# Output-projection products beside the sample's mixers: where the 36 units stand in TensorE's order

## The chip, the cores and the metric

The kernel runs on all 8 cores of one Trainium2 chip, two dies of four cores. Its time is the device time of the slowest core, in microseconds (us); the time reported is the median of several executions. Each core has its own engines: TensorE (PE, with weight loads as PEld), VectorE (DVE), ScalarE (ACT), GpSimd (POOL) and SyncE (SP, which issues DMAs). They run their own instruction lists and meet only through semaphores.

## The reference, cut to what matters

One layer of a hybrid decoder, over a prompt of 4096 tokens and a sample batch of 8 x 8 tokens. Four mixers (A attention, B gated DeltaNet, C HGRN2, D pooling) read columns of one input projection; their outputs are joined and multiplied by `w_out`:

```
y_a, k_rows, v_rows = _mixer_attn(a_q, a_k, a_v, a_g, kv)
y_b, conv_new, sd_new = _mixer_delta(b_qkv, b_g, b_beta, b_a, ...)
y_c, sh_new = _mixer_hgrn(c_q, c_f, c_i, c_g, ...)
y_d, pool_new = _mixer_pool(d_x, d_g, ...)
y = jnp.concatenate([y_a, y_b, y_c, y_d], axis=-1) @ w_out[layer]
x = x + y
```

Each core holds 512 prompt tokens (four tiles of 128) and one sequence of the sample (8 tokens). All products are made in parts: a float32 operand is split in a high and a low part, and a product is high x high, low x high and high x low.

## The kernel before, in words

A core runs its stages one after the other: `prefix_states` (the states before its own tokens), `project_own`, `own_mixers` (B, C, D on its own 512 tokens), then `sample_mixers` (L178 on), `attend_classes` and `attend_cache` (A), and `finish`, which makes the rest of the output projection, adds it and normalises.

`sample_mixers` runs B, C and D for the sample's 8 tokens: a chain of small steps that goes from engine to engine. Names that end in `_ps` are results of PE in PSUM, which another engine copies or combines; `need` waits for one (L355), `done` announces one. The order of the instructions on each engine is written out by hand in one function `mix` per engine (PE from L483). In the order of PE: transposes and pool products, the first transposed inputs, `back_ps`, `kcT_ps`, `knT_ps`, `kbT_ps`, `qnT_ps`, `qgT_ps`, then the pair products `kk_ps` and `kq_ps` (L570), three levels of a triangular inverse (`z_ps`, `xz_ps`, `Xt_ps`, `zy_ps`), each with steps on ACT (Z), DVE (X, Y, tmp) and POOL (the couplings `Am`, `acc`), and after the last level `wT_ps`, `kg_ps`, `vn_ps`, `oB_ps`, `dSB_ps`, `oC_ps` and `dSC_ps` (L673). DVE then makes the states and the output rows (`y_ready`, L1109), which POOL stores.

Beside this chain the stage makes the partial output projection of three of the core's own tiles (`PARTIAL` = 3) over the six 128-row blocks of `w_out` that belong to B, C and D (`OUT_K` = 6). One unit is one block for one half of 512 output columns: three matmuls of 128x512 (`split_products`, L1197). There are 2 x 6 x 3 = 36 units. Units 0 to 11 are tile 0, both halves in turn block by block, so unit 2k waits for weight block k; units 12 to 23 are tile 1, first one half over all blocks, then the other; units 24 to 35 are tile 2 likewise:

```
t, m = divmod(n, 2 * OUT_K)
k, half = (m // 2, m % 2) if t == 0 else (m % OUT_K, m // OUT_K)
if t == 0:
    pe.wait_ge(w_low, k + 1)
    ...
elif k == 0:
    pe.wait_ge(partial_ready, 2 * (t - 1) + half + 1)
```

`w_low` counts the weight blocks whose low part DVE has made (`weights_low`, L904), behind the high part of ACT. Each half has one bank of PSUM (`pj`); when its six units are done, DVE's `partial_sum(t, half)` (L909) adds the bank to `sums` and sets `partial_ready`, and the next tile may use the bank. After the stage, semaphores are cleared behind a barrier of all engines, and `attend_classes` begins with `c_s`. SP issues the loads of that stage within this one (`ahead`), some of them behind `gated_ready` and four low parts.

Of the kernel before, what the change touches and what calls it, by code (L numbers as in the profile page):

```python
# [177 lines left out]
def sample_mixers(nc, io, ahead):  # L178
# [7 lines left out]
    with ExitStack() as ctx:  # L186
# [67 lines left out]
        SB = sb("SB", [D, H, SEGS, D])  # L254
# [26 lines left out]
        OUT_K = KD - LATE_K  # L281
# [138 lines left out]
        def _(pe):  # L420
# [48 lines left out]
            def products(*units):  # L469

                for n in units:
# [4 lines that stand above are left out]
                        pe.wait_ge(turned_low, 2 * PARTIAL)  # L476
                    elif k == 0:
                        pe.wait_ge(partial_ready, 2 * (t - 1) + half + 1)
                    last = split_products(nc, pj[half][:, :], [a[:, t, k, :] for a in yT], parts, k,
                                          slice(512 * half, 512 * half + 512), start=(k == 0), stop=(k == OUT_K - 1))  # L480
                    if k == OUT_K - 1:
                        last.then_inc(partial_ps, 1)

            def mix(ch):
# [49 lines left out]
                done(last, "back_ps")  # L534
                products(4, 5)

                settled()
# [3 lines left out]
                heads_to_fm(c[4], zf, "kcT_ps")  # L541
                products(6, 7)

# [7 lines left out]
                heads_to_fm(c[0], columns(qk[:, 4:8, :]), "knT_ps")  # L551
                products(8)
                settled()
                need(pe, "kb_ready", ch)
                heads_to_fm(c[1], columns(kb[:, :, :]), "kbT_ps")
                products(9)
                settled()
# [7 lines left out]
                c_level(ch, 0)  # L565
                products(10, 11)

# [5 lines left out]
                each_head(c[1], R, lambda h: knT[:, h, :], lambda h: qnT[:, h, :], "kq_ps")  # L573
                products(12)

                for k in range(NL):
# [14 lines left out]
                    else:  # L591
                        each_head(c[0], R, lambda h: Am[k % 2][:, h, :], lambda h: X[:, h, :], "z_ps")
                    products(13 + k)
                    if k == 1:
# [11 lines left out]
                    if k + 1 < NL:  # L606
                        c_level(ch, k + 1)
                products(16, 17)
                need(pe, "Y_ready", ch, NL)
# [3 lines left out]
                each_head(c[0], R, lambda h: kbg[:, h, :], lambda h: Y[:, h, :], "wT_ps", D)  # L613
                products(18)

# [6 lines left out]
                done(last, "kg_ps")  # L622
                products(19)
                pe.wait_ge(late_loads, 32)
# [8 lines left out]
                done(last, "vn_ps")  # L633
                products(20, 21)

# [7 lines left out]
                done(last, "oB_ps")  # L643
                products(22)

# [8 lines left out]
                done(last, "dSB_ps")  # L654
                products(23)

# [7 lines left out]
                done(last, "oC_ps")  # L664
                products(24, 25)

# [6 lines left out]
                done(last, "dSC_ps")  # L673
                products(*range(26, 2 * OUT_K * PARTIAL))

# [181 lines left out]
        def _(dve):  # L857
# [58 lines left out]
            def mix(ch):  # L916
# [137 lines left out]
                for b in range(SEGS):  # L1054
# [3 lines left out]
                    else:  # L1058
                        done(ins, "vCx_ready")
                partial_sum(1, 0)  # L1060
                need(dve, "vn_ps", ch)
# [17 lines left out]
                for state, egl, read, inc, banks, name in (  # L1079
# [8 lines left out]
                    for h in range(H):  # L1088
# [4 lines left out]
                        else:  # L1093
                            done(ins, name)
                    if state is SB:
                        partial_sum(1, 1)

# [10 lines left out]
                done(tt(y[:, BW:2 * BW], oBC[:, 4:8, :].rearrange("p h d -> p (h d)"), sig[:, 2, :], M),  # L1108
                     "y_ready")  # L1109
                partial_sum(2, 0)  # L1110
                partial_sum(2, 1)
# [2768 lines left out]
PARTIAL = NT - 1  # L3880
# [690 lines left out]
```

## Time and profile before

| | us |
|---|---|
| median of 3 runs | 1371.72 (1371.66 to 1376.44) |
| the profiled execution | 1378.59 |
| span of its slowest core (4) | 1376.7 |
| PE busy in that span | 1194.8 (87%) |
| DVE, ACT, POOL busy | 601.6, 463.4, 280.3 |
| mean granted clock of core 4 | 0.896 |

The profile shows one execution. "Granted clock" is the TensorE clock that the throttle lets through, as a share of 2.4 GHz: 1.00, or 0.50 for 1.2 GHz. Busy time of PE counts matmuls from start to a modelled end, so overlapping ones count once and their length is more than their distance. In a timeline, the first number is the start in us from the start of that core's span, the second the length of the group; `x8` are eight instructions in one group; what stands in brackets is PE's idle time before it and what ended it. A row of a stretch has its ends, its length, then busy us and count of instructions (x) for PE, PEld, DVE, ACT and POOL, the mean granted clock, the busy share of the DMA engines and GB/s. Each core has its own zero of time: the same step comes some microseconds earlier on one core than on another.

### The profile page before, as it was taken

To read this page: it belongs to the slowest core of one execution; us is meant where nothing else is said; L and a number is where in the kernel's file an instruction comes from. 1 tells how busy PE (TensorE), PEld (TensorE's weight loads), DVE (VectorE), ACT (ScalarE), POOL (GpSimd) and SP (SyncE) were. 2 spreads that over 40 slices of the span, in tenths; PEclk is the share of its full clock that TensorE was granted. 3 is DMA by queue.
4 is the path that set the end of the run, shared out by engine and by line. 5 is a ranking of instruction groups with operands and counts; after the bars stand their busy time and mean duration, and the time that the engine had idled before them with its cause. 6 is when DMAs were issued, how large, how long until landed. Compare 5 with 4: busy or idle time off the path is not lost. (4 is left out here: it accounts for less than half of the span.)

```text
span 1376.7 us, 46092 instructions; the slowest of 8 cores (1355.5 to 1376.7 us)
## 1 busy us (share of the span) xinstructions
PE 1194.8 (87%) x20819; PEld 1040.0 (76%) x20819; DVE 601.6 (44%) x1339; ACT 463.4 (34%) x986; POOL 280.3 (20%) x296
## 2 busy tenths in 40 slices
PE   3799999889999999999999999799785583899784
PEld 2688888879999999999999996677675563667553
DVE  3754455455355353453552410424147232637344
ACT  3643342533443334334433211412253100606321
POOL 0242144033131241231312100000032120200201
PEclk9899999999999999999999999889875555589888
DMA  8612102111202102112021123730000012724531
GB/s 214 165 38 63 34 34 64 56 42 33 62 20 79 49 34 79 39 43 70 12 79 49 37 79 111 213 118 4 7 2 6 4 48 55 263 97 127 168 93 62
DMA packets 76432, 98.05 MB, mean 71 GB/s; under 512 B 12755, under 2 KB 64185, under 8 KB 76102
## 3 DMA queue, kind: packets, MB, share of 16 engines
q1 hardware_dynamic: 72656, 89.72, 22.4%
q0 software_dynamic: 2272, 5.02, 1.0%
q8 instruction: 165, 2.70, 0.8%
q10 hardware_dynamic: 1310, 0.37, 0.1%
q14 instruction: 29, 0.24, 0.1%
HBM read 80.17 MB, written 15.48 MB: 69 GB/s over the span
## 5 line engine op out<-in xcount | busy, mean ns | idle before, releaser
L1657 PE MATMUL p_pj<-p_x_high,p_w_high 128*128 128x256 f32 x672 | 202.6, 301 | 23.9 <-DVE p_w_low L2054 23.4
L1657 PE MATMUL p_pj<-p_w_high,p_x_high 128*128 128x264 f32 (+3 forms) x704 | 220.2, 313 | 1.5 <-DVE p_w_low L2054 1.4
L1657 PE MATMUL p_pj<-p_w_low,p_x_high 128*128 128x264 f32 (+3 forms) x704 | 203.2, 289 | 0.0
L1657 PE MATMUL p_pj<-p_w_high,p_x_low 128*128 128x264 f32 (+3 forms) x704 | 202.8, 288 | 0.0
L1657 PE MATMUL p_pj<-p_x_high,p_w_low 128*128 128x256 f32 x672 | 190.6, 284 | 0.0
L1657 PE MATMUL p_pj<-p_x_low,p_w_high 128*128 128x256 f32 x672 | 190.5, 283 | 0.0
L1657 PEld LDWEIGHTS p_pj<-p_x_high,p_w_high 128*128 128x128 f32 x672 | 128.6, 191 | 27.5 <-issue 23.7
L1657 PEld LDWEIGHTS p_pj<-p_w_high,p_x_high 128*128 128x128 f32 (+1 forms) x704 | 132.3, 188 | 10.7 <-issue 1.2
L1657 PEld LDWEIGHTS p_pj<-p_w_low,p_x_high 128*128 128x128 f32 (+1 forms) x704 | 132.6, 188 | 3.4
L1657 PEld LDWEIGHTS p_pj<-p_w_high,p_x_low 128*128 128x128 f32 (+1 forms) x704 | 132.6, 188 | 2.8 <-issue 0.2
L1657 PEld LDWEIGHTS p_pj<-p_x_low,p_w_high 128*128 128x128 f32 x672 | 129.0, 192 | 0.6
L1657 PEld LDWEIGHTS p_pj<-p_x_high,p_w_low 128*128 128x128 f32 x672 | 128.8, 192 | 0.0
L2276 POOL TENSOR_TENSOR p_to_col<-p_masks,p_logs 128x512 f32<-128x512 f32 x14 | 18.0, 1289 | 370.0 <-DVE p_logs L2162 370.0
L1996 ACT ACTIVATE p_Z<-p_b 128x256 f32<-128x256 f32 x70 | 26.7, 381 | 179.5 <-PE p_b L1773 169.2
L2069 DVE TENSOR_TENSOR p_x_low<-p_x_raw,p_x_high 128x512 fp32r<-128x512 f32 (+1 forms) x68 | 47.1, 695 | 78.8 <-ACT p_x_high L1901 78.7
L2294 POOL TENSOR_TENSOR p_Am<-p_decay,p_masks 128x256 f32<-128x256 f32 x70 | 53.3, 796 | 90.9 <-DVE p_decay L2181 90.9
L2270 POOL TENSOR_TENSOR work<-work,p_cv_tap 128x512 f32<-128x512 f32 x42 | 57.6, 1371 | 3.3
L2523 PE MATMUL a_pj<-a_w_high,a_h_high 128*128 128x512 f32 (+2 forms) x128 | 49.5, 386 | 7.8 <-DVE a_w_low L2625 7.7
L2523 PE MATMUL a_pj<-a_w_low,a_h_high 128*128 128x512 f32 (+2 forms) x128 | 49.1, 384 | 0.0
L2523 PE MATMUL a_pj<-a_w_high,a_h_low 128*128 128x512 f32 (+2 forms) x128 | 49.1, 383 | 0.0
L2211 DVE TENSOR_TENSOR work<-work,p_b 128x256 f32<-128x256 f32 x56 | 23.4, 417 | 55.1 <-PE p_b L1773 54.5
L1773 PE MATMUL p_b<-work,p_Am 32*32 32x32 f32 x3584 | 42.7, 194 | 4.5 <-POOL p_Am L2294 3.8
(631 smaller groups left out, 2388.6 us busy)
## 6 DMA issues: line engine op xcount, KB each, us to landing
p_x_raw<-in_x_fm SPq DMA_DIRECT2D x32, 512.0 KB, 5.9
p_x_rows<-in_x_rows SPq DMA_DIRECT2D x16, 1024.0 KB
work<-in_w_in SPq DMA_DIRECT2D x8, 1024.0 KB, 10.9
work<-in_w_in SPq DMA_DIRECT2D x12, 512.0 KB, 7.7
att_rows<-p_rows SPq DMA_DIRECT2D x20, 256.0 KB, 2.2
wo<-in_w_out SPq DMA_DIRECT2D x6, 512.0 KB, 8.6
c_kT<-att_rows SPq DMA_DIRECT2D x10, 256.0 KB, 4.7
work<-in_x_fm SPq DMA_DIRECT2D x2, 1024.0 KB, 9.9
```

Of the source, the lines that this page charges most:

```text
L1657: last = mm(out, lhs[a], rhs[b], start=start and n == 0, stop=stop and n == 2)
L1773: last = mm(out[ps, u * width:(u + 1) * width], lhs[ps, u, :], rhs[ps, u, :], start=True, stop=True)
L1996: done(do(Z[:, :, :], by_unit(z_out), ACT.Copy), "z_ready")
L2069: done(tt(x_low[s % 2][:, ks, 0:n], x_raw[:, ks, 0:n], x_high[s % 2][:, ks, 0:n], SUB), "low_ready")
L2211: done(tt(X[:, :, :], X[:, :, :], by_unit(xz_out), SUB), "X_ready")
L2270: done(tt(out, out, cv_tap[:, :, :], A), "conv_v")
L2276: done(tt(to_col[:, :, :, :], negs.unsqueeze(2).broadcast_to([P, 2, UNITS, CHUNK]), over(logs[:, 3, :], CHUNK).unsqueeze(1).broadcast_to([ ...
L2294: done(tt(Am[:, k, :, :], At[:, 0, :, :], units(level[k]), M), "am_ready")
L2523: last = nc.tensor.matmul(out, lhs, rhs, start=(k == 0 and a == b == 0), stop=(k == KD - 1 and a == 1))
```

## The change

Units move in PE's list, and two sums in DVE's. Nothing is added or removed. Before, after the first four units, one to three units stood behind most steps of the mixers. After, tile 0 stands in three groups of four: 0 to 3 as before, 4 to 7 behind the transposes of `kcT_ps`, 8 to 11 behind the first decay product `c_level(ch, 0)` and ahead of `kk_ps`. All 24 units of tiles 1 and 2 stand behind `dSC_ps`, the mixers' last product. DVE's two sums of tile 1 move from within the state updates to behind `y_ready`, ahead of those of tile 2.

```diff
--- before.py
+++ after.py
@@ -532,14 +532,12 @@
                     b, k = (c[0], n) if n < 4 else (c[1], n - 4)
                     last = transpose(b[0:R, k * P:(k + 1) * P], cvs[:, n, :])
                 done(last, "back_ps")
-                products(4, 5)
-
                 settled()
 
                 need(pe, "kC_ready", ch)
                 need(pe, "gcol_tm", ch)
                 heads_to_fm(c[4], zf, "kcT_ps")
-                products(6, 7)
+                products(4, 5, 6, 7)
 
                 need(pe, "qcT_ready", ch)
                 need(pe, "kcT_ready", ch)
@@ -549,11 +547,9 @@
 
                 need(pe, "qk_normed", ch)
                 heads_to_fm(c[0], columns(qk[:, 4:8, :]), "knT_ps")
-                products(8)
                 settled()
                 need(pe, "kb_ready", ch)
                 heads_to_fm(c[1], columns(kb[:, :, :]), "kbT_ps")
-                products(9)
                 settled()
                 need(pe, "yD_ready", ch)
                 heads_to_fm(c[2], columns(qk[:, 0:4, :]), "qnT_ps")
@@ -563,7 +559,7 @@
                 heads_to_fm(c[5], columns(qg[:, :, :]), "qgT_ps")
 
                 c_level(ch, 0)
-                products(10, 11)
+                products(8, 9, 10, 11)
 
 
                 need(pe, "knT_ready", ch)
@@ -571,7 +567,6 @@
                 each_head(c[0], R, lambda h: knT[:, h, :], lambda h: kbT[:, h, :], "kk_ps")
                 need(pe, "qnT_ready", ch)
                 each_head(c[1], R, lambda h: knT[:, h, :], lambda h: qnT[:, h, :], "kq_ps")
-                products(12)
 
                 for k in range(NL):
                     if k:
@@ -590,7 +585,6 @@
                         done(last, "z_ps")
                     else:
                         each_head(c[0], R, lambda h: Am[k % 2][:, h, :], lambda h: X[:, h, :], "z_ps")
-                    products(13 + k)
                     if k == 1:
                         need(pe, "QKt_ready", ch)
                         need(pe, "qnT_ready", ch)
@@ -605,13 +599,11 @@
                         each_head(c[2], R, lambda h: Z[:, h, :], lambda h: Y[:, h, :], "zy_ps")
                     if k + 1 < NL:
                         c_level(ch, k + 1)
-                products(16, 17)
                 need(pe, "Y_ready", ch, NL)
 
 
                 need(pe, "scaled_ready", ch)
                 each_head(c[0], R, lambda h: kbg[:, h, :], lambda h: Y[:, h, :], "wT_ps", D)
-                products(18)
 
                 settled()
 
@@ -620,7 +612,6 @@
                 for h in range(H):
                     last = transpose(c[4][0:R, h * D:(h + 1) * D], kgT[:, h, :])
                 done(last, "kg_ps")
-                products(19)
                 pe.wait_ge(late_loads, 32)
 
                 need(pe, "wT_ready", ch)
@@ -631,7 +622,6 @@
                         last = mm(out, window(wTx, h, b), SB[:, h, b, :], start=False,
                                   stop=(b == SEGS - 1))
                 done(last, "vn_ps")
-                products(20, 21)
 
                 need(pe, "vn_ready", ch)
                 need(pe, "qgx_ready", ch)
@@ -641,7 +631,6 @@
                         mm(out, window(qgx, h, b), SB[:, h, b, :], start=(b == 0), stop=False)
                     last = mm(out, QKt[:, h, :], vn[:, h, :], start=False, stop=True)
                 done(last, "oB_ps")
-                products(22)
 
                 need(pe, "qcT_ready", ch)
                 need(pe, "kg_ready", ch)
@@ -652,7 +641,6 @@
                     v = vBx[:, h, :, :]
                     last = mm(out, kend[:, h, :], v, start=True, stop=True)
                 done(last, "dSB_ps")
-                products(23)
 
                 need(pe, "qcg_ready", ch)
                 need(pe, "cacc_ready", ch)
@@ -662,7 +650,6 @@
                         mm(out, window(qcgx, h, b), SC[:, h, b, :], start=(b == 0), stop=False)
                     last = mm(out, acc[:, h, :], vC[:, h, :], start=False, stop=True)
                 done(last, "oC_ps")
-                products(24, 25)
 
                 need(pe, "SB_ready", ch)
                 need(pe, "vCx_ready", ch)
@@ -671,7 +658,7 @@
                     v = vCx[:, h, :, :]
                     last = mm(out, kg[:, h, :], v, start=True, stop=True)
                 done(last, "dSC_ps")
-                products(*range(26, 2 * OUT_K * PARTIAL))
+                products(*range(2 * OUT_K, 2 * OUT_K * PARTIAL))
 
             def c_level(ch, k):
 
@@ -1057,7 +1044,6 @@
                         st.do(ins)
                     else:
                         done(ins, "vCx_ready")
-                partial_sum(1, 0)
                 need(dve, "vn_ps", ch)
                 for h in range(H):
                     out, e, q = (own_columns(qcgx)[:, h], fm(EG[:, :, :])[:, h], fm(qcT[:, :, :])[:, h])
@@ -1092,8 +1078,6 @@
                             st.do(ins)
                         else:
                             done(ins, name)
-                    if state is SB:
-                        partial_sum(1, 1)
 
                 need(dve, "oB_tm", ch)
                 need(dve, "oC_tm", ch)
@@ -1107,6 +1091,8 @@
                 st.do(tt(y[:, 0:BW], oBC[:, 0:4, :].rearrange("p h d -> p (h d)"), sig[:, 0, :], M))
                 done(tt(y[:, BW:2 * BW], oBC[:, 4:8, :].rearrange("p h d -> p (h d)"), sig[:, 2, :], M),
                      "y_ready")
+                partial_sum(1, 0)
+                partial_sum(1, 1)
                 partial_sum(2, 0)
                 partial_sum(2, 1)
 
```

## Rows read from the trace of the kernel before

**Rows 1.** spans and mean granted clock of cores 3, 4 and 6

```profile
core 3: 1368.5 us, clock 0.903
core 4: 1376.7 us, clock 0.896
...
core 6: 1372.0 us, clock 0.904
```

**Rows 2.** line L1202, first pass of every unit: cores 3, 4, 6 in turn

```profile
L1202 PE MATMUL sample_pj<-s_high,sample_yT_high x36: 393/496/763, 1184.6 to 1230.9; 128*128 128x512 f32 x36
...
L1202 PE MATMUL sample_pj<-s_high,sample_yT_high x36: 392/502/796, 1184.5 to 1237.9; 128*128 128x512 f32 x36
...
L1202 PE MATMUL sample_pj<-s_high,sample_yT_high x36: 393/498/796, 1183.6 to 1231.6; 128*128 128x512 f32 x36
```

**Rows 3.** PE in order of time, core 4: start, length, operation, idle before

```profile
1194.96 0.50 PE L1202 MATMUL sample_pj<-s_high,sample_yT_high 128*128 128x512 f32 x1 [2.72 <-DVE s_low L907]
```

**Rows 4.** stretches (PE, PEld, DVE, ACT, POOL busy; clock; DMA): core 3, then core 4

```profile
1202.08:1231.76 29.68, 28.81 (x221) 18.80 (x220) 12.29 (x43) 2.96 (x13) 2.30 (x9) 1.00 0.35 120
...
1107.30:1110.50 3.20, 1.75 (x42) 1.26 (x40) 2.00 (x6) 0.00 (x0) 0.00 (x0) 1.00 0.00 0
...
1196.00:1204.69 8.69, 8.69 (x40) 5.37 (x38) 4.18 (x10) 1.65 (x10) 2.21 (x2) 0.50 1.05 352
...
1226.90:1233.40 6.50, 6.50 (x21) 4.73 (x20) 2.70 (x8) 0.51 (x2) 0.00 (x0) 0.50 0.08 20
```

**Rows 5.** stretches of cores 5, 4, 0 in the first burst, core 6 later

```profile
1178.40:1181.50 3.10, 3.08 (x7) 2.48 (x8) 3.07 (x6) 2.20 (x3) 3.10 (x3) 0.50 0.43 122
...
1184.50:1189.10 4.60, 4.60 (x11) 3.63 (x12) 3.51 (x6) 2.70 (x4) 4.20 (x7) 0.50 0.54 195
...
1183.50:1189.40 5.90, 5.86 (x15) 4.17 (x16) 3.45 (x6) 2.42 (x4) 4.28 (x7) 0.50 0.80 267
...
1221.40:1224.70 3.30, 3.30 (x10) 2.09 (x9) 0.42 (x1) 0.37 (x1) 0.00 (x0) 0.50 0.02 5
```

**Rows 6.** PE in order of time, core 4, products at either clock

```profile
1227.40 0.63 PE L1202 MATMUL sample_pj<-s_high,sample_yT_high 128*128 128x512 f32 x1
1227.82 0.63 PE L1202 MATMUL sample_pj<-s_low,sample_yT_high 128*128 128x512 f32 x1
...
1237.68 0.39 PE L1202 MATMUL sample_pj<-s_high,sample_yT_low 128*128 128x512 f32 x1
1237.91 0.40 PE L1202 MATMUL sample_pj<-s_high,sample_yT_high 128*128 128x512 f32 x1
```

**Rows 7.** PE in order of time: cores 3 and 4, then core 4's own mixers

```profile
1219.16 0.67 PE L653 MATMUL sample_c<-sample_vBx,sample_kend 8*64 8x64 f32 x8
...
1228.81 1.11 PE L672 MATMUL sample_c<-sample_vCx,sample_kg 8*64 8x64 f32 x8
...
1107.96 0.41 PE L3085 MATMUL o_K<-o_SB,o_kbgT 64*32 64x64 f32 x8 [0.58 <-DVE o_SB L3398]
...
1112.78 0.64 PE L3085 MATMUL o_K<-o_SB,o_kbgT 64*32 64x64 f32 x8 [0.57 <-DVE o_SB L3398]
```

**Rows 8.** core 3 in order of time, PE, then DVE and ACT

```profile
1202.08 0.35 PE L440 MATMUL sample_c<-sample_kbT,sample_knT 64*8 64x8 f32 x8
...
1213.40 0.27 PE L629 MATMUL sample_c<-sample_vb,s_kv 8*8 8x64 f32 x2
...
1215.04 0.50 PE L1202 MATMUL sample_pj<-s_high,sample_yT_high 128*128 128x512 f32 x1
...
1204.23 0.17 DVE L1035 TENSOR_TENSOR s_kv<-sample_tables,s_kv 8x32 f32<-8x32 f32 x1
...
1206.12 0.19 ACT L822 ACTIVATE sample_Z<-sample_c 8x32 f32<-8x32 f32 x1 [0.55 <-PE sample_c L440]
...
1211.40 0.36 ACT L832 ACTIVATE sample_wTx<-sample_c 64x8 f32<-64x8 f32 x4 [3.13 <-PE sample_c L440]
```

**Rows 9.** DVE in order of time, core 4, the output gating's last step

```profile
1233.60 0.41 DVE L1108 TENSOR_TENSOR wo<-sample_oBC,sample_sig 8x256 f32<-8x256 f32 x1
```

## Prediction

> **What bounds the kernel now.** I read four views in this order: the spans of the cores, the product line (L1202) on several cores, the granted clock in stretches around the sample's mixers, and the order of PE's work there. The time is that of the slowest core: core 4 with 1376.7 us, then core 6 with 1372.0 and core 3 with 1368.5 [rows 1]. The stage of this change runs between 1161 and 1240 us, with 108 matmuls of the partial projection in it. From the first to the start of the last product weight pass it takes 46.3 us on core 3 (1184.6 to 1230.9), 48.0 on core 6 and 53.4 on core 4 [rows 2]: the same work, seven microseconds apart. The clock makes the difference. Core 3 has a granted clock of 1.00 from the first pair product kk_ps to the last projection product, 29.68 us with PE busy for 28.81 [rows 4]; core 4 has 0.50 (1.2 GHz) from 1196.0 to 1204.69 and again from 1226.9 to 1233.4 [rows 4]. So PE is the bound here, in program order: the mixers' chain of small steps through DVE, ACT and POOL is hidden under the projection's products, and what is left idle is one wait of 2.72 us for DVE's low part of a weight block, before unit 6 [rows 3], and some 0.9 us behind kq_ps.
>
> **The change, part by part.** No instruction is added or removed: 36 units of three matmuls stay, and ten places where a unit or two stood between mixers' steps are emptied. I count from T0, the start of kk_ps (1202.08 on core 3), to the end of the last product (1231.76 there): 29.7 us now [rows 4, 8].
>
> *Second burst, units 4 to 7.* It is not one burst: unit 6 needs the fourth low part, which DVE makes only after the back-transposes' results, and the wait of 2.72 us [rows 3] stays. Units 4 and 5 merely stand behind the two kcT transposes. Cost: 0.
>
> *Third burst, units 8 to 11.* Units 8 and 9 no longer fill PE while DVE makes kb, qg and the D branch. PE now waits for DVE there, up to about 1199.4 on core 3, and then 12 matmuls run at one pitch. Pitches: 0.233 us at the full clock (two starts, 1237.68 and 1237.91), 0.425 at the half one (1227.40 and 1227.82) [rows 6]. 12 x 0.233 is 2.8, plus the start of a burst: kk_ps comes at about 1202.7, 0.6 later than now. On core 4, at half clock there, the products are longer than the waits that they covered: 0.1.
>
> *The chain, now bare, from T0 to the last mixers' product.* Level 0: Y is made by DVE at T0+2.15 (1204.23) [rows 8], behind the two partial sums, which stay. Now unit 12 delays the next steps; without it X is ready at T0+2.45. Level 1: POOL's coupling and differences, ACT's exponential (Z's size), Z of 0.19, PE's 0.35 twice (kk_ps's time, the same form) and DVE's 0.17 give X at T0+4.05 [rows 8]. Level 2: transposes and z_ps, Z 0.19, zy_ps 0.35, DVE 0.17: Y at T0+5.45. Then wT_ps (as long as dSB_ps) and ACT's wTx 0.36 [rows 8]: vn_ps starts at T0+6.6, where it now starts at T0+11.3 (1213.40) [rows 8]. Behind it vn_ps, ACT's copy of vn (0.5 with its waits, the size of wTx's), oB_ps, dSB_ps, oC_ps and dSC_ps: 1.63 + 0.5 + 1.63 + 0.6 + 1.63 + 0.6 = 6.6. The 1.63 is from vn_ps's start at 1213.40 to the next unit at 1215.04 [rows 8], eight products at 0.205; the 0.6 is dSB_ps's 0.67 without its drain [rows 7]. So the chain is 13.2 us **at the full clock**.
>
> It won't have that clock. On core 6 the clock is 0.50 from 1221.4 to 1224.7 [rows 5], on core 4 from 1226.9 [rows 4], on both right after a stretch in which PE had done dSB_ps, one unit and oC_ps. Core 3 passed the same place at 1.00 [rows 4]. After the change there is no unit at all for 13 us, so I take every core to lose the clock in it. What the half clock costs: dSB_ps takes 0.67 on core 3 at 1.00, dSC_ps of the same shape 1.11 on core 4 at 0.50 [rows 7]: 0.44 each, and 0.4 for wT_ps and the kg transposes by that ratio. vn_ps, oB_ps and oC_ps are not seen at 0.50 anywhere. The nearest row is a recurrence step of the own mixers with 64 columns: 0.41 at 1107.96, where the clock was 1.00 [rows 4], 0.64 at 1112.78, where it had fallen [rows 7], 1.55 times as long. Bounds: nothing (the pace of 0.205 a product may not be the clock's), and a doubling, 1.63 each. I take 1.55, so 0.9 each, as the shape is close: 2.7. Together 0.9 + 0.4 + 2.7, about 3.9: chain 17.1; bounds 14.2 (clock lost late, no more than 1.0) and 19.3.
>
> *The last burst, 24 units, 72 matmuls.* It starts at whatever clock the chain left. How long a burst stays at 0.50: the first burst of the stage on core 5 was 3.1 us at 0.50, on core 4 4.6, on core 0 5.9 [rows 5]. With 4.7 us, core 4's, 11 matmuls at 0.425, then 61 x 0.233: 18.9. With the ends 18.2 and 19.6. All at full clock it would be 16.8.
>
> *Sum on an undisturbed core (3):* 0.6 + 17.1 + 18.9 = 36.6 in place of 29.7, **+6.9** (ends +3.0 and +9.8). Core 6, whose stage is 1.7 longer than core 3's now [rows 2] by the clock that it lost at 1221.4, ends like core 3: +5.2. Core 4, from its kk_ps at 1204.69 to 0.9 after the last unit's start at 1237.9, 34.1 us [rows 2, 4], with much of it at half clock already: 0.1 + 17.1 + 18.9 - 34.1 = +2.0.
>
> *Moved sums and queues.* The two partial sums of tile 1 now stand behind y_ready on DVE. In the old order the output gating ends 4 us after the last mixers' product is out (1234.0 against 1229.9 on core 4, its second half at 1233.60) [rows 7, 9]; unit 24, the first that needs a sum of tile 1, comes 36 matmuls into the burst, 10 to 13 us after it starts. The cover is 6 us: cost 0; without it 0.7 a sum, the length of one. Nothing else queues behind those sums. SP waits for the gated rows and for both states before it issues more loads and state stores; all come earlier counted from T0 or well ahead of the burst's end. POOL's store of y is 10 us ahead of the end: 0. The end of the stage, sum (2,1) and barrier, is untouched.
>
> *The whole:* in the profiled execution core 4 goes to 1378.7, core 6 to 1377.2, core 3 to 1375.4 [rows 1]. The profiled time is 1378.59, 1.9 us above its span, so it becomes 1380.6, **+2.0**. But that execution is 6.9 us above the median of 1371.72, which had no core like 4 as its slowest; there +5.2 (a core like 6) to +6.9 (like 3) counts. I take +5.8, nearer to core 6, the slower of the two in the profile: **1377.5 us**, 0.42% slower, inside the half per cent below which a measurement of this kernel can't tell a change from none.
>
> **A rule on the clock.** On core 4 a stretch with three pauses of mixers' steps between units stayed at 0.50 (1196.0 to 1204.69, PE busy throughout) [rows 4], while each first burst of four units rose [rows 5]. The Trainium skill, "TensorE: Matmul & The Clock Gate", section "Loop structure matters more than you think", says that the loop order decides whether matmuls stay warm, back-to-back being good and gaps between them bad. It speaks for the bursts and against the bare chain between them. Read as favouring this change it is the first rival; read against it, the forecast.
>
> **Rivals.** *First: density pays.* The last burst at full clock from its start, and the chain too: 0.6 + 13.2 + 16.8 = 30.6 against 29.7, +0.9 on an undisturbed core and -3.4 on core 4. Time 1372.6. For it: first bursts rise within 3.1 to 5.9 us. Against: all of them begin at 0.50, and they follow sparse work like this chain's. Even so nothing here gains over half a per cent (6.9 us); a core's loss is at most 7 us now and would have to vanish on the slowest core alone. *Second, on the slower side: accumulating pairs at half clock take double.* vn_ps, oB_ps and oC_ps at 3.26 in place of 2.53 us, 2.2 more, so +9.1 on a core like 3 or +7.4 on one like 6; time 1380.2, over the bound. It decides from a price of about 0.32 us a product on, when the slowest core is a core like 3. For it: the full-clock pace of 0.205 is slow for 64 columns, as if each pair waited for the one before to drain, and draining goes by the clock. Against: the recurrence rows' 1.55. *Third: the slowest core is one like 4 before and after,* +2.0: 1373.7. For it: profile and highest run (1376.44). Against: two of three runs at 1371.7. *Fourth: the change doesn't do what it says:* the middle burst stays split by 2.72 us; that is certain and already in the sum at 0.
>
> **How the numbers follow.** Forecast 0.58 (1374.5 to 1380; a third of it lies above 1378.6), first rival 0.14, second 0.15, third 0.09, and 0.04 for a gain over half a per cent by a cause that I don't see, about 1364. Faster 0.04; slower 0.15 + 0.20 = 0.35; same the rest, 0.61. The range leaves out the 0.04 and the tails: 1372.0 to 1382.0.
>
> **What would show it.** From kk_ps to the last product about 36 us on every core, the cores less apart than now; a granted clock of 0.50 from a few microseconds after kk_ps until 3 to 6 us into the last burst; vn_ps as start of T0+6.6; oB_ps against 1.63 us; units 12 to 35 without a pause, unit 24 among them; the 2.7 us before unit 6 still there. A clock of 1.00 through vn_ps and oB_ps, or a burst that starts at 1.00, makes it wrong towards 1372.6; a pair price over 0.32, towards 1380.

## The result, and the profile after

| | before | after |
|---|---|---|
| median, us | 1372.70 (20 runs, 1369.42 to 1384.44) | 1378.28 (18 runs, 1372.24 to 1380.99) |
| ratio after/before, 95% interval | | 1.0032 [1.0018, 1.0047] |
| the profiled execution | 1378.59 | 1379.21 |
| its slowest core | 4, 1376.7 | 0, 1377.4 |

The change costs 0.32%, by the ratio 4.4 us (2.5 to 6.5). The predicted time was 1377.5, and the forecast of a kernel slower by less than half a per cent held. In some executions, whatever the kernel, the cores of one die show a lower clock and take some per cent longer; these are left out of every figure (with its two, the median of after is 1378.51).

The two profiled executions alone, 0.6 us apart, would not have shown the loss: the one of before is 6 us above its median. In it the clock was held at 0.81 for stretches ahead of this stage, on core 4 for 58 us in all between 827 and 951, on core 3 for 12; no other trace here has that level. It is seen in this row of the kernel before (core 4, columns as in [rows 4]), and it may be part of the six microseconds:

```profile
908.50:922.50 14.00, 14.00 (x55) 11.66 (x54) 1.39 (x2) 0.00 (x0) 0.00 (x0) 0.81 0.65 204
```

The kernel's time is a maximum over eight cores. A steadier number is the mean of the spans of all eight cores. A second set of runs gives 1363.1 +- 0.4 before and 1368.2 +- 0.7 after: +5.1 us, +- 0.8. The experiments below use it beside the ratio. Each trace shows one execution; stage times out of it are given for all eight cores.

The page of after, head and section 1 (busy time, share, instructions), then spans and mean granted clock of three cores:

```profile
span 1377.4 us, 46092 instructions; the slowest of 8 cores (1358.3 to 1377.4 us)
PE 1191.6 (87%) x20819; PEld 1039.6 (75%) x20819; DVE 601.5 (44%) x1339; ACT 463.0 (34%) x986; POOL 280.5 (20%) x296
```

```profile
core 0: 1377.4 us, clock 0.896
...
core 3: 1360.6 us, clock 0.903
core 4: 1358.3 us, clock 0.904
```

The same number of instructions, and PE busy for 3 us less on the slowest core than before: nothing of the 5 us can be read here, nor from the list of cores, where core 4 is now the fastest. The stage has to be measured inside each core. The product line (L1202 before, L1188 now) on core 0 gives its ends; before they were 46.3, 48.0 and 53.4 us apart on three cores [rows 2], now 55.7:

```profile
L1188 PE MATMUL sample_pj<-s_high,sample_yT_high x36: 391/394/795, 1184.0 to 1239.7; 128*128 128x512 f32 x36
```

From the first product's start to kk_ps (T0), and from T0 to the last product's end, on cores 0 to 7:

```
                 0     1     2     3     4     5     6     7    mean
before, T0-end  29.7  31.2  29.7  29.7  34.1  29.7  31.2  33.6  31.1
after,  T0-end  36.9  37.2  36.7  36.7  35.7  37.0  35.7  35.8  36.5
before, to T0   17.4 to 17.7 on six cores, 20.2 on 4 and 7      18.2
after,  to T0   19.6  17.0  18.6  18.6  19.6  19.9  19.6  19.9  19.1
```

The stage is 6.3 us longer in the mean (49.3 to 55.6), 5.4 of it behind T0. The stretches of core 0 (columns as in [rows 4]) show what PE runs with, in place of the unbroken 1.00 that core 3 had [rows 4]:

```profile
1189.40:1195.60 6.20, 3.68 (x20) 2.57 (x20) 4.08 (x10) 4.86 (x12) 1.11 (x1) 1.00 0.97 332
1196.00:1202.30 6.30, 5.41 (x34) 4.10 (x33) 3.73 (x9) 1.65 (x10) 2.13 (x2) 0.50 1.09 365
1202.70:1205.80 3.10, 1.72 (x25) 1.06 (x23) 1.76 (x8) 0.00 (x0) 0.45 (x2) 1.00 0.68 267
1206.10:1220.97 14.87, 12.96 (x127) 6.84 (x123) 5.02 (x22) 2.45 (x11) 1.29 (x6) 0.50 0.43 144
1220.97:1226.40 5.43, 5.43 (x14) 4.27 (x14) 3.31 (x9) 0.51 (x2) 0.56 (x1) 0.50 0.11 27
1226.90:1240.54 13.64, 13.64 (x59) 10.60 (x57) 2.08 (x3) 0.00 (x0) 0.00 (x0) 1.00 0.00 0
```

The fourth row is the bare chain: 0.50 from 2.4 us after T0 (1203.63) to its end, and the last burst begins with 5.4 us at 0.50. On every core the clock falls between 2.4 and 5.4 us after T0 and is back between 20.2 and 23.4 us after it. PE of core 0 in order of time (start, length, operation, idle before and its releaser); these rows answer to [rows 3, 7, 8]:

```profile
1194.59 0.50 PE L1188 MATMUL sample_pj<-s_high,sample_yT_high 128*128 128x512 f32 x1 [2.52 <-DVE s_low L894]
...
1198.25 0.35 PE L425 MATMUL sample_c<-sample_tables,sample_qk 8*128 8x8 f32 x2 [0.89 <-DVE wo L988]
...
1203.63 0.35 PE L440 MATMUL sample_c<-sample_kbT,sample_knT 64*8 64x8 f32 x8
...
1205.91 0.35 PE L440 MATMUL sample_c<-sample_Ml 64*8 64x8 f32 x8 [1.10 <-DVE sample_Ml L881]
...
1207.42 0.34 PE L440 MATMUL sample_c<-sample_Z,s_kv 8*8 8x8 f32 x8 [0.89 <-ACT sample_Z L809]
...
1211.01 0.37 PE L620 MATMUL sample_c<-sample_vb,s_kv 8*8 8x64 f32 x2
1211.31 0.38 PE L622 MATMUL sample_c<-sample_SB,sample_wTx 64*8 64x64 f32 x2
...
1213.99 0.38 PE L631 MATMUL sample_c<-sample_SB,sample_qgx 64*8 64x64 f32 x2 [0.46 <-ACT sample_vn L829]
...
1216.44 1.11 PE L642 MATMUL sample_c<-sample_vBx,sample_kend 8*64 8x64 f32 x8
...
1219.93 1.11 PE L659 MATMUL sample_c<-sample_vCx,sample_kg 8*64 8x64 f32 x8
1220.97 0.80 PE L1188 MATMUL sample_pj<-s_high,sample_yT_high 128*128 128x512 f32 x1
```

The wait before unit 6 is still there, 2.52 us. The waits of the chain that units used to cover are now open (1.10, 0.89, 0.46). vn_ps comes 7.4 us after T0, where on core 3 it came 11.3 after it [rows 8], and the last burst 17.34 after T0 (22.4 before, on a core at full clock).

On core 2 the clock fell only 5.4 us after T0 (1199.18). Its levels ran at 1.00, and vn_ps still comes 7.37 us after T0, where core 0 with its levels at 0.50 has 7.38. The stretch of core 2, its first product of vn_ps, and DVE's last step of level 1 on core 0, done at T0+4.34:

```profile
1199.18:1204.50 5.32, 2.67 (x70) 2.08 (x70) 2.86 (x15) 0.60 (x3) 1.73 (x8) 1.00 0.55 211
```

```profile
1206.55 0.37 PE L620 MATMUL sample_c<-sample_vb,s_kv 8*8 8x64 f32 x2
...
1207.80 0.17 DVE L1028 TENSOR_TENSOR s_kv<-s_kv,sample_c 8x32 f32<-8x32 f32 x1 [0.41 <-PE sample_c L440]
```

On DVE, for [rows 9] (same columns): the output gating ends at 1225.1, and each partial sum waits for PE, not PE for it:

```profile
1224.73 0.41 DVE L1092 TENSOR_TENSOR wo<-sample_oBC,sample_sig 8x256 f32<-8x256 f32 x1
1228.04 0.69 DVE L901 TENSOR_TENSOR wo<-sample_pj,wo 128x512 f32<-128x512 f32 x1 [2.91 <-PE sample_pj L1188]
```

### The profile page after: what moved, and what is told of

Read it like the earlier page. It is cut to its first block and busy times, and to the rows that moved or that the text cites. A ratio compares the mean times of both kernels' runs of the same rounds, so it can differ in the third digit from the quotient of the medians.

```text
span 1377.4 us, 46092 instructions; the slowest of 8 cores (1358.3 to 1377.4 us)
## 1 busy us (share of the span) xinstructions
PE 1191.6 (87%) x20819; PEld 1039.6 (75%) x20819; DVE 601.5 (44%) x1339; ACT 463.0 (34%) x986; POOL 280.5 (20%) x296
## 5 line engine op out<-in xcount | busy, mean ns | idle before, releaser
L1643 PEld LDWEIGHTS p_pj<-p_w_high,p_x_high 128*128 128x128 f32 (+1 forms) x704 | 131.9, 187 | 10.8 <-issue 1.2
L2197 DVE TENSOR_TENSOR work<-work,p_b 128x256 f32<-128x256 f32 x56 | 23.4, 417 | 55.1 <-PE p_b L1759 54.5
L2252 POOL TENSOR_TENSOR p_cv_tap<-p_kv,p_convw 128x512 f32<-128x512 f32 x42 | 45.5, 1084 | 3.3
```

The source lines that it names most:

```text
L1643: last = mm(out, lhs[a], rhs[b], start=start and n == 0, stop=stop and n == 2)
L2197: done(tt(X[:, :, :], X[:, :, :], by_unit(xz_out), SUB), "X_ready")
L2252: done(tt(cv_tap[:, :, :] if tap else out, kv[:, 2:4, tap:tap + TOKENS], over(convw[:, 4:6, tap], TOKENS), M), "conv_v")
```

## The experiments

The theory: the loss is the clock, lost while the mixers' chain runs without products between its steps, and carried into the last burst. Rivals: a cost of the rearranged first tile; a cost of the chain's own waits that no clock would give back; or a wait at the burst (for sums, for banks). Ratios below are against runs of before on the same chip, with 95% intervals.

**The changed kernel again** (`a0_after`), as the measure for the others.

> The changed kernel once more, as the yardstick for the others on the same chip. My theory (the bare mixers' chain loses the clock): from kk_ps to the last product 35.7 to 37.2 us on every core, against 29.7 on an undisturbed core before; granted clock 0.50 from about 3 to 5 us after kk_ps until 3 to 6 us into the last burst; time 4 to 7 us above before. The rival (the middle bursts of tile 0 make the loss, through a later kk_ps) expects the same total, but can't be told apart here: for that are the next two runs.

Measured: 1378.04 against 1372.88, 1.0035 [1.0006, 1.0063], mean of the cores' spans +5.1 us. T0 to end 35.8 to 37.2 on its cores, the whole stage 56.0 in the mean. The result repeats.

**Only the part behind T0** (`e1_tail`): tile 0 as before; units 12 to 35 behind dSC_ps, and the sums moved.

```diff
-                products(12)
...
-                products(26, ..., 35)
+                products(12, ..., 35)
...
+                partial_sum(1, 0)
+                partial_sum(1, 1)
```

> Only the 24 units of tiles 1 and 2 and their sums are moved; tile 0 stands as before. My theory: nearly the whole loss is here: kk_ps to the last product 35.5 to 37, first product to kk_ps 17.5 on most cores as before, time +3.5 to +5.5 us against before. The rival (middle bursts make the loss): at most +1 us, as then only the order of the last products differs.

Measured: 1378.12, 1.0029 [1.0001, 1.0057], cores' mean +4.9 us; T0 to end 35.7 to 37.0. Core 1 in stretches (columns as in [rows 4]):

```profile
1181.20:1192.40 11.20, 8.28 (x54) 5.57 (x51) 8.20 (x19) 6.51 (x22) 3.33 (x3) 1.00 1.06 360
1192.47:1194.30 1.83, 0.79 (x21) 0.57 (x20) 1.43 (x4) 0.00 (x0) 0.45 (x2) 1.00 0.94 316
1194.90:1214.60 19.70, 17.76 (x139) 10.67 (x136) 8.32 (x31) 2.96 (x13) 1.59 (x7) 0.50 0.38 121
1215.30:1229.28 13.98, 13.98 (x60) 10.92 (x59) 2.08 (x3) 0.00 (x0) 0.00 (x0) 1.00 0.01 3
```

It came to T0 (1192.47) with 11 us of full clock behind it and lost it 2.2 us into the bare chain. T0 to end is 36.8 us on it, and 36.5 to 36.8 on the four cores that came to T0 at half clock and kept it. So this part alone makes the whole loss, within the error of 0.9 us, and what the clock did before T0 hardly matters to it.

**Only the part ahead of T0** (`e2_head`): tile 0 in three groups of four, all else as before.

```diff
-                products(4, 5)
...
-                products(6, 7)
+                products(4, 5, 6, 7)
...
-                products(8)
...
-                products(9)
...
-                products(10, 11)
+                products(8, 9, 10, 11)
```

> Only tile 0's units stand in bursts (4 to 7, 8 to 11); tiles 1 and 2 interleaved as before. My theory: kk_ps to the last product 29.7 on an undisturbed core; first product to kk_ps 18 to 19.5 instead of 17.5, as PE waits for VectorE where units 8 and 9 stood and the clock may fall in the gaps; time +0.5 to +2 us. The rival: +3 us or more, most of the change's loss.

Measured: 1372.04, 0.9995 [0.9963, 1.0028], cores' mean -0.2. Its kk_ps comes later, 16.9 to 19.8 us after the first product and mostly about 19, but T0 to end is 29.7 on three cores and 31.2 to 32.7 on five. Core 0, where the clock fell ahead of the third group, rose within it and held from T0 (1197.92) on:

```profile
1190.60:1196.40 5.80, 5.12 (x33) 3.87 (x32) 3.54 (x9) 1.64 (x10) 1.94 (x2) 0.50 1.09 366
1197.92:1227.59 29.67, 28.80 (x221) 18.83 (x220) 12.28 (x43) 2.96 (x13) 2.31 (x9) 1.00 0.29 95
```

No cost of the rearranged first tile can be measured, where 0.5 to 2 us had been expected. With `e1_tail` it makes the account: +4.9 and -0.2, beside the +5.1 of the whole (each +- 0.6 to 0.9).

**Fillers where the units stood** (`e4_filled`): the changed kernel, with 14 extra units (42 matmuls, unit 12 made again each time) where units 12 to 25 had been. The output stays the reference's, as unit 12 proper overwrites them. If the clock is what the burst lacks, the burst must get short, though the kernel does more work.

```diff
+            def fill(units=1):
+                for _ in range(units):
+                    pe.wait_ge(partial_ready, 1)
+                    split_products(nc, pj[0][:, :], [a[:, 1, 0, :] for a in yT], parts, 0,
+                                   slice(0, 512), start=True, stop=True)
...
                 each_head(c[1], R, lambda h: knT[:, h, :], lambda h: qnT[:, h, :], "kq_ps")
+                fill()
```

> The changed kernel, with 14 more units put where units 12 to 25 stood before: each is unit 12's three matmuls once more, overwritten later, so the outputs stay the reference's and PE has 42 matmuls more. It tells the clock from the wait. My theory: with PE dense beside the chain the clock stays at 1.00 on most cores, vn_ps to oB_ps take 1.63 us each instead of 2.46, and the last burst runs at full clock from its start, 16.8 us for 24 units instead of 18.3 to 19.8; kk_ps to dSC_ps's end 22.4 as before the change; kk_ps to the last product 39.2; so 1.2 ms-scale numbers: +2.5 us against the changed kernel for +9.8 us of matmuls at full clock. The rival (the last burst is slow for itself, by its density on all eight cores or by waits for the sums, not by the clock that the chain left): the burst stays at 18.3 or more, and the time is +4.5 us or more against the changed kernel.

Measured: 1384.43 against 1373.70, 1.0080 [1.0046, 1.0114], cores' mean +10.8. Core 2 from T0 to the burst, and the burst of 72 products (columns as before):

```profile
1195.97:1218.39 22.42, 21.55 (x192) 13.25 (x191) 7.10 (x31) 2.46 (x11) 1.74 (x8) 1.00 0.48 166
1218.39:1235.45 17.06, 17.06 (x74) 13.46 (x72) 5.38 (x12) 0.51 (x2) 0.56 (x1) 1.00 0.04 9
```

The same burst takes 17.06 us on all eight cores in place of 18.3 to 19.8 (mean 19.1), and the pairs of vn_ps run at 0.205 a product again. That prices the clock in the burst at 2.1 us. The fillers, 42 x 0.233 = 9.8 us of products, lengthen the way from T0 to the burst only from 17.34 to 22.42 on the cores that keep the clock (five lost it for 3.4 us at dSC_ps: 23.9). So 4.7 us of the bare chain are waits and half clock, in which products between the steps cost nothing. The two split the 6.8 us that T0 to end is longer than on a core of before at full clock (36.5 against 29.7). Most of the 4.7 is clock: vn_ps, oB_ps and oC_ps take 1.63 here and 2.45 in the changed kernel, dSB_ps and dSC_ps 0.67 and 1.11, together 3.3 us.

The burst came out as expected and the time did not. The theory had +2.5 us against the changed kernel, the rival +4.5 or more. The stage is 3.9 us longer in the traces (59.5 and 55.6 in the mean), and by the cores' means the kernel is 5.7 us slower (10.8 against 5.1, +- 1.2). Of the 1.4 us that the stage is longer than expected, 0.9 is the dip that five cores still had; the 1.8 from the stage to the time stay open.

**Half the dose** (`e6_levels_only`): before, with only units 20 to 25 moved behind dSC_ps, and DVE's sum (1,1) behind y_ready; units 12 to 19 stay beside the inverse's levels.

```diff
                 done(last, "vn_ps")
-                products(20, 21)
...
-                products(26, ..., 35)
+                products(20, ..., 35)
```

> The kernel before, with only units 20 to 25 (those between vn_ps, oB_ps, dSB_ps, oC_ps and dSC_ps) moved behind dSC_ps; units 12 to 19 stay beside the levels. A half dose. My theory: vn_ps starts at kk_ps + 11.3 at full clock as before; the clock then falls in the bare stretch of 7 to 10 us on most cores, before the burst of 16 units (48 matmuls, 11.2 us at full clock); kk_ps to the last product 31.5 to 34; time +1.5 to +3.5 us. The rival (loss in proportion to moved units or to nothing but the first levels' exposed waits): 29.7 to 30.5, time within 1 us of before.

Measured: 1375.15, 1.0004 [0.9987, 1.0021], cores' mean +1.4 +- 0.8; T0 to end 32.2 to 34.8. Core 2 (T0 at 1193.07):

```profile
1193.07:1208.20 15.13, 13.80 (x142) 8.37 (x141) 6.25 (x26) 1.71 (x9) 1.74 (x8) 1.00 0.53 172
1204.40:1208.50 4.10, 3.64 (x38) 1.78 (x38) 0.93 (x6) 0.57 (x2) 0.00 (x0) 1.00 0.99 307
1208.80:1212.40 3.60, 3.60 (x26) 1.70 (x25) 1.02 (x5) 0.37 (x1) 0.00 (x0) 0.50 0.30 117
1215.70:1225.25 9.55, 9.54 (x41) 7.33 (x40) 2.23 (x5) 0.00 (x0) 0.56 (x1) 1.00 0.02 3
```

The clock of this core holds as long as units stand between the levels; on all eight it falls 13 to 17 us after T0, where the bare steps now are. In the second row PE does vn_ps and oB_ps alone, busy for 3.64 of 4.10 us, and right behind it the clock falls; in the third, the small steps up to the burst, it is busy without a gap at 0.50. Steps with 8 rows or 8 columns keep PE busy in the profile; they didn't keep its clock.

**The fourth weight block earlier** (`e3_early_part`, `e3b_early_part`: one kernel twice; `e5_after_early`: the same in the changed kernel). ACT's high and DVE's low part of weight block 3 go right behind those of block 2, so that unit 6 need not wait 2.7 us. That asks what the second burst is worth if it is really one.

```diff
                 weights_high(2)
+                weights_high(3)
...
-                weights_high(3)
...
                 weights_low(2)
+                weights_low(3)
...
-                weights_low(3)
```

> The kernel before, with the high and low part of weight block 3 made one step earlier on ScalarE and VectorE (behind those of block 2, where both engines are idle), so unit 6 need not wait 2.7 us. My theory: that wait shrinks to under 0.5 us, kk_ps comes 1.5 to 2.5 us earlier, and fewer cores show the clock at 0.50 between unit 5 and kk_ps; time -2 to -4 us. The rival view, that the wait is covered since the chain's own steps (the normalised q and k) come late anyway: kk_ps at most 0.5 us earlier, time within 0.5 us of before.

> The earlier part once more on the kernel before: its stage was 3.2 us shorter in the trace (first product to last, mean of the cores), its times were not. If the stage's gain is real in the times, the mean of the cores' spans is 2 to 3 us below before; if it is given back elsewhere (a later stage, a start), within 1 us, and the trace must then show a stage that is longer by as much.

> The changed kernel with weight block 3's parts made one step earlier, so the second burst is truly dense (4 to 7 without the 2.5 us wait). My theory: first product to kk_ps falls from 19.6 to about 16.5 us; kk_ps to the last product stays 36 to 37; time -2 to -3 us against the changed kernel, still +2 or more against before. The rival (all four units together keep the clock, and the chain then starts warm and stays): kk_ps to the last product 33 or less and a time at or below before.

Measured: 1375.80, 1.0007 [0.9979, 1.0035], the second time 1374.72, 1.0005 [0.9978, 1.0032]; in the changed kernel 1378.39, 1.0031 [1.0009, 1.0054], the same loss as without it. The cores' mean is 0.3 and 0.4 us under that of before, within its error of 0.9. Both gains that had been expected, 2 to 4 and 2 to 3 us, are missing: a dense second burst brings nothing that can be measured. In the changed kernel the wait has only moved (PE of core 4 now waits 2.08 us for DVE behind the transposes), and every core has the half clock for 3.4 us or more ahead of T0. For the kernel before the stage in the traces suggests why: 45 us from the first product to the last on six cores in one execution, on two in the other; 47 to 53 on most of the others, and 61.5 on one. Cores 6 and 3 of `e3b_early_part`, each from T0 to the end of the last product, and a stretch of core 3:

```profile
1194.96:1224.64 29.68, 28.81 (x221) 18.82 (x220) 12.28 (x43) 2.96 (x13) 2.29 (x9) 1.00 0.56 175
```

```profile
1195.90:1236.00 40.10, 39.23 (x206) 22.46 (x205) 10.36 (x40) 3.74 (x19) 1.91 (x9) 0.50 0.36 121
1201.48:1244.13 42.65, 41.78 (x221) 25.07 (x220) 12.38 (x43) 2.96 (x13) 2.28 (x9) 0.59 0.21 68
```

The same 221 instructions in the same execution, 29.68 us on one core and 42.65 on another, with nothing between them but the clock: core 3 stayed at 0.50 for 41 us. The gain of the earlier part (two microseconds on a core that keeps its clock, 47.2 to 45) goes where a core loses it at the wait that remains ahead of unit 8 (1.2 us).

**Fillers in the kernel before** (`e8_wait_filled`): ten dummy matmuls ahead of unit 6, where PE waits, and three behind kq_ps. They write banks that nobody reads before they are overwritten; the output stays the reference's.

```diff
+            def fill(n, bank):
+                for _ in range(n):
+                    mm(bank[:, :], yT[0][:, 0, 0, :], parts[0][:, 0, 0:512], start=True, stop=True)
...
                 heads_to_fm(c[4], zf, "kcT_ps")
+                need(pe, "G_ready", tile)
+                fill(10, c[5])
                 products(6, 7)
...
+                fill(3, c[3])
                 products(12)
```

> The kernel before, with PE's two waits filled by extra 128x512 matmuls into a free bank (10 before unit 6, 3 behind kq_ps; their results are overwritten, the outputs are the reference's). Not a single wait or step of the mixers is shorter. My theory: the clock alone makes the cores differ, and it falls in these waits: with them filled it stays at 1.00 from the first burst to the last product on nearly all cores, the stage (first product to last) is 47 to 47.6 us on them, where it was 47.1 to 54.3, the mean of the cores' spans falls by 1.5 to 3 us and the time by 1 to 3 us. The rival (the falls come from elsewhere, or more matmuls only add work): falls as before, time the same or up to 1.5 us more.

Measured: 1373.75 against 1375.47, 0.9987 [0.9967, 1.0008]; cores' mean 1364.0 +- 0.7 against 1365.6 +- 0.4, lower by the least that was expected, while the time (1 to 3 us expected) is not clear of no change. First product to T0 16.2 to 17.6 on every core (17.4 to 20.2 before), so the fall at this wait is gone. But T0 to end is 29.7 on four cores and 32.4 on four. Core 0 (T0 at 1193.13):

```profile
1180.90:1210.90 30.00, 29.60 (x231) 18.98 (x229) 14.87 (x46) 8.58 (x32) 5.07 (x11) 1.00 0.77 259
1211.60:1217.80 6.20, 6.20 (x28) 2.99 (x27) 1.11 (x2) 0.37 (x1) 0.00 (x0) 0.50 0.00 0
```

The theory had it at full clock on nearly all cores. After 30 us at 1.00 the clock falls at the next thin place, dSB_ps and oC_ps with one unit between them, where cores 4 and 6 of before lost it too [rows 4, 5].

**Earlier part and fillers together** (`e7_early_filled`): `e3_early_part` with 3 fillers behind the cprod_ps products, 5 behind knT_ps and 3 behind kq_ps. The output stays the reference's.

```diff
                 each_head(c[4], R, lambda h: kcT[:, h, :], lambda h: qcT[:, h, :], "cprod_ps")
+                need(pe, "G_ready", tile)
+                fill(3, c[5])
...
                 heads_to_fm(c[0], columns(qk[:, 4:8, :]), "knT_ps")
+                fill(5, c[5])
                 products(8)
...
+                fill(3, c[3])
                 products(12)
```

> The earlier part of weight block 3 (on the kernel before) and fills in what is left of PE's waits: 3 matmuls behind cprod_ps, 5 behind knT_ps, 3 behind kq_ps. My theory: the run with the earlier part alone had two kinds of cores, 44.9 us (clock kept) and 51 to 61 us (clock lost before unit 8); with the fills nearly all are of the first kind, 45 to 45.6 us; mean of the cores' spans -3 to -5 us against before, time -2.5 to -5 us. The rival (the falls are not tied to these waits): both kinds remain, time within 1.5 us of before.

Measured: **1371.63 against 1375.47, 0.9959 [0.9939, 0.9979]**, cores' mean -3.4 us +- 0.8: faster than the kernel before. (Before itself had 1363.1 as its cores' mean on this chip in the first set of runs and 1365.6 in this one, so only runs of one set are compared.) Core 0 from the clock's rise to T0 and from T0 to the end, then its fillers (L487) in order of time:

```profile
1191.80:1202.25 10.45, 10.38 (x62) 7.06 (x60) 7.16 (x18) 5.44 (x21) 3.32 (x3) 1.00 1.05 335
1202.25:1231.94 29.69, 29.68 (x224) 19.31 (x223) 12.28 (x43) 2.96 (x13) 2.29 (x9) 1.00 0.41 137
```

```profile
1195.76 0.97 PE L487 MATMUL sample_c<-s_high,sample_yT_high 128*128 128x512 f32 x3
...
1196.87 1.43 PE L487 MATMUL sample_c<-s_high,sample_yT_high 128*128 128x512 f32 x5
...
1202.73 0.97 PE L487 MATMUL sample_c<-s_high,sample_yT_high 128*128 128x512 f32 x3
```

PE has no wait left there, and T0 to end is 29.7 on all eight cores, the stage 45.1 to 46.4. The 11 fillers are 2.6 us of useless products (11 x 0.233). The three behind kq_ps stand in a wait of 0.9 us and cost nothing: T0 to end is 29.7 with and without them. The eight ahead of T0 make the way to it 15.5 to 16.7 us, where a core of the run without them that kept its clock had 15.2 to 15.6.

**Three more fillers ahead of the first product** (`e9_more_filled`), on top of `e7_early_filled`:

```diff
+                for _ in range(3):
+                    mm(c[5][:, :], yT[0][:, 0, 0, :], yT[0][:, 1, 0:4, :].rearrange("p k t -> p (k t)"),
+                       start=True, stop=True)
                 products(0, 1, 2, 3)
```

> The same with 3 more matmuls in PE's wait of 1.4 us just ahead of the first product. My theory: the first burst leaves 0.50 up to 1.4 us earlier on some cores, worth 0.7 us at most where it does; first product to last 44 to 45.6; time 0 to 0.7 us below the run without them. The rival: no change in when the clock rises, time +0 to +0.3.

Measured: 1373.72, 0.9980 [0.9964, 0.9996], cores' mean 1362.8 +- 0.4; 0 to 0.7 us less than without them had been expected. First product to T0 14.6 to 16.0, but T0 to end 29.7 on two cores only, 31.2 to 35.5 on six: the clock fell 18 to 21 us after T0, at dSB_ps and oC_ps. The extra fillers move the phase and don't make the later thin place safe. By the cores' means the two runs are not told apart (0.6 us, +- 0.8). So part of what `e7_early_filled` shows in its trace may be the luck of its phase, and its interval is of runs on one chip.

## Why the prediction was right, and where not

The forecast's mechanism was the right one, and two of its terms were off. That the time came so near is in part luck, as the points on the bare chain and on the sum say.

- *The bound* held: PE in its program order, at the clock it is granted. `e1_tail` and `e2_head` put the loss behind T0, and `e4_filled` gives it the name of clock and open waits.
- *Second burst, cost 0*: held. The wait before unit 6 is 2.52 us (2.72 before), and making the burst truly dense changed nothing (`e5_after_early`, 1.0031).
- *Third burst, kk_ps later by 0.6, 0.1 on a half-clock core*: **mis-sized**. First product to kk_ps is 18.6 to 19.9 us on seven cores and 17.0 on one, where before it was 17.4 to 17.7 on six and 20.2 on two: 1.1 to 2.5 later on five cores. I had priced the open waits and the twelve products at 0.233. What came was a fall of the clock about where units 6 and 7 end, so eight of the twelve products of core 0 ran at 0.425. Behind T0 I had reckoned with a fall in sparse work; here, where the units between the transposes are gone too, I had not. In the mean it is +0.9, since the two slow cores of before didn't get slower. In the time it can't be seen (`e2_head`, -0.2 +- 0.6).
- *The bare chain, 17.1*: 17.34 on every core. Inside it the start of vn_ps was **mis-sized**: T0+7.4, where the sum had 6.6, or 7.0 with the half-clock term of wT_ps and kg_ps. The rest is in level 1: its X was ready at T0+4.34 on core 0 (DVE, L1028), not at 4.05, and Y after level 2 at 5.77, not at 5.45. The clock isn't the reason, as it was at 0.50 in level 1 on core 0 and at 1.00 on core 2, and vn_ps comes at T0+7.38 and 7.37. Steps that wait for other engines cost the same at either clock here; I had added up their pieces too short. The accumulating products behind it took 0.08 less each than priced, which gave 0.2 of it back, and my terms of half clock add up to 4.0, not 3.9. So the 17.1 is near by misses that partly cancel.
- *Pairs at half clock, 1.55 times*: each group of two instructions, a product in the prediction's count, takes 0.306 us (1211.01 to 1211.31) against 0.205, and oB_ps as a whole 2.45 (1213.99 to 1216.44) against 1.63: 1.5 times. The second rival needed 0.32 or more, and at its own price 3.26 us; it is out. No run shows what it supposed of draining.
- *dSB_ps and dSC_ps, 0.44 more each*: 1.11 both, as taken.
- *The last burst, 18.9 (18.2 to 19.6)*: 18.3 to 19.8, mean 19.1. It starts at 0.50 for 2.8 to 6.1 us, 4.5 in the mean, where 4.7 was taken.
- *First rival, density pays*: out. The chain doesn't keep the clock and the burst doesn't start with it. The Trainium skill, "TensorE: Matmul & The Clock Gate", section "Loop structure matters more than you think", says that the loop nest decides whether matmuls stay warm, and sets back-to-back ones, good, against a long wait for a DMA between them, bad. The trace agrees that a burst brings the clock up (the last one after 2.8 to 6.1 us); for this kernel the other half decides, what stands between the bursts.
- *Third rival, the slowest core is like 4 before and after*: out, by the medians (1373.7 was its time). Core 4's T0 to end went from 34.1 to 35.7, +1.6 in place of +2.0, but its span fell from 1376.7 to 1358.3, where I had it rise to 1378.7: which core is slowest changes with the execution, by more than this stage makes.
- *Moved sums, cost 0*: held. The gating ends at 1225.1 and unit 24 is due at 1232; no product waits for a sum.
- *Sum*: T0 to end 35.7 to 37.2 (36.0 worked out), and the cores closer together, as said. The lower end of the sum, +3.0, should have been +3.3 (0.6 + 14.2 + 18.2 - 29.7). The time: +5.8 predicted, +5.6 by the medians, +4.4 by the ratio, +5.1 by the cores' mean. The +5.8 was a choice between +5.2 and +6.9 for a slowest core like 6 or like 3 of one execution, and no run bears that choice out.

Open: one trace of each kernel gives the stage +6.3 us, the cores' means +5.1. The stage before varies by core and execution (46 to 54 in one trace, and one core of `e3b_early_part` at 61), so that 49.3 of a single execution may be low for the average; it wasn't settled. Nor was a bare chain seen at full clock beyond T0+5.4 (core 2), as the only thing tried to keep the clock there was more products. And `e4_filled` took some 2 us more than its trace accounts for.

The account of the whole, in one line: 42 products went from places where half of their 9.8 us cost nothing (4.7 us, `e4_filled`, of which some 3.3 is the half clock that they kept away) to one where each costs its full pitch, and 2.1 us of half clock in the last burst were added to that.

## What to carry to other kernels

Dense work that stands between the small steps of a chain does two things that a busy share doesn't show: it covers the steps' waits, and it holds TensorE's clock for the small steps and for what follows. Before gathering such work in a burst, read the granted clock in the stretch that is left bare, and price every product of it at the pitch it will have, and the chain's gapless steps at half clock. Where a clock falls at a wait for another engine, a few dummy products there can pay (11 of them and an earlier operand: 0.4%, 0.2 to 0.6), but look at every thin place behind it, on all cores, since the clock then falls at the next.

## What the runs showed of the hardware that wasn't expected

- One program, one execution, two kinds of cores: the same 221 instructions of PE in 29.68 us on core 6 and 42.65 on core 3. Which kind a core is changes with the execution and with small shifts upstream: with three more fillers six cores had 31 to 35 us in place of 29.7, in one execution each.
- PE busy for 3.64 of 4.10 us and the clock falling behind it (`e6_levels_only`), or busy for 12.96 of 14.87 at 0.50 throughout (after, core 0): small products (8x8, 8x64, 64x8) fill the busy row and didn't hold the clock.
- The half clock cost nothing in the steps that wait for other engines: vn_ps starts at T0+7.38 with the levels at 0.50 and at T0+7.37 with them at 1.00.
- In one execution of before, and in none of the other twelve traces, the clock was at 0.81 for 12 to 58 us of a core, ahead of this stage.
- Small accumulating products take 1.5 times, not twice, as long at half clock (0.205 to 0.306 us a group of two), while the eight products of dSB_ps go from 0.67 to 1.11 and a 128x512 product from 0.233 to 0.425.
